# A two-block model kernel: other order of the first loads, and of jobs, splits and normalisation in its odd attention layer

### What does this kernel compute?

```python
for layer in range(2):                       # first block
    h = rmsnorm(x, norm_g[layer])
    if layer == 0:                           # even: convolution and attention
        u_val, u_gate, z_a, q, k, v, z_b = split(h @ e_w_in, 7 * 512)
        y = concat(conformer_conv(u_val, u_gate) * silu(z_a),
                   moba_attention(rmsnorm(q), rmsnorm(k), v) * silu(z_b))
    else:                                    # odd: compressed, selected, window and banded attention
        q_c, kc, vc, ks, vs, kw, vw, g_c, z_c, q_d, k_d, v_d, z_d = split(h @ o_w_in)
        kcmp = rmsnorm(silu(blocks(kc) @ k_w1 + k_b1) @ k_w2 + k_b2)   # 15 blocks of 32 tokens
        vcmp = silu(blocks(vc) @ v_w1 + v_b1) @ v_w2 + v_b2
        o_c = g0 * softmax_attention(q_c, kcmp, vcmp) + g1 * selected(q_c, ks, vs) + g2 * window(q_c, kw, vw)
        o_d = banded(q_d, k_d, v_d, sinks)
        y = concat(merge(o_c) * silu(z_c), merge(o_d) * silu(z_d))
    x = x + y @ w_out[layer]
for l in range(2):                           # second block
    x = x + 0.5 * swiglu(rmsnorm(x)); x = x + mixer(rmsnorm(x)); x = x + 0.5 * swiglu(rmsnorm(x))
return rmsnorm(x)
```

### What does the change do?

The first loads come in another order: x, the first gain row and the identity, two weight tiles, then parameters and further constants, then four weight tiles; ScalarE no longer waits for constants, because its epsilon is set by a memset. In the even layer the tiles of job 10 are split on ScalarE ahead of the head norms. In the odd layer the compression tiles stand at other places of the stream and are multiplied in single tiles between jobs; jobs 7, 11, 12 and 13 can be run one tile at a time; VectorE calls its hook after the normalisation of a step instead of before it; splits, banks and waits follow. Two output rows are split later.

```diff
         def _(sp):
             for t in range(NTT):
                 sp.dma_start(X[:, t, :], x_in[t * P:(t + 1) * P, :]).then_inc(sem("x_loaded"), 16)
-
-            sp.dma_start(CSTt[:, 0:CST_HEAD], csts[:, 0:CST_HEAD]).then_inc(sem("head_loaded"), 16)
-            sp.dma_start(PARt[:], params).then_inc(sem("head_loaded"), 16)
+            sp.dma_start(G[:], gains_in[0:1, :].broadcast_to([P, D])).then_inc(sem("head_loaded"), 16)
+            sp.dma_start(CSTt[:, 0:CST_FIRST], csts[:, 0:CST_FIRST]).then_inc(sem("head_loaded"), 16)
             for t in range(NSLOT):
+                if t == 2:
+                    sp.dma_start(PARt[:], params).then_inc(sem("params_loaded"), 16)
+                    sp.dma_start(CSTt[:, CST_FIRST:CST_HEAD], csts[:, CST_FIRST:CST_HEAD])\
+                      .then_inc(sem("params_loaded"), 16)
                 sp.dma_start(slot_of(t), stream[t]).then_inc(sem(f"w_loaded{t}"), 16)
...
         def _(act):
-            act.wait_ge(sem("head_loaded"), HEAD)
             act.wait_ge(sem("zeros_made"), 1)
...
             def even_layer(jb0, hn0, ph):
                 act.preload_act_table_set("natural_log_exp_and_others")
+                split_to(SPLIT["even"][2][10])
                 headnorms("even", hn0, [(i, 4 + i) for i in range(4)])
...
-    u += qd[:2] + wk + qd[2:] + [one(s(10)), one(s(4)), one(s(6)), one(s(11)), one(gates)] + wv
+    u += qd[:2] + [wk[1]] + qd[2:] + [one(s(10))]
+    u += [one(s(4)), one(s(6)), one(s(11)), one(gates)] + wk[2:] + wv
...
-ODD_BANKS = [0, 1, 2, 3, 0, 1, 2, 3, 3, 3, 3, 2, 2, 3]
+ODD_BANKS = [0, 1, 2, 3, 0, 1, 2, 1, 3, 2, 3, 2, 3, 2]
+ODD_WAITS = {4: 1, 5: 2, 6: 3, 7: 6, 8: 4, 9: 7, 10: 9, 11: 10, 12: 11, 13: 12}
+COMPRESSION_TILES = ((4, 7, 15, 16), (17, 18, 19, 20))
...
                 J(0)
                 J(1)
+                compress(0, (0,))
                 J(2)
-                compress(0)
+                compress(0, (1,))
                 J(3)
                 J(4)
-                folded(0)
                 J(5)
+                compress(0, (2,))
                 J(6)
+                compress(0, (3,))
                 headnorm("odd", hn0, 0, 5)
                 headnorm("odd", hn0, 1, 7)
                 pe.wait_ge(sem("job_out"), jb0 + 5)
                 headnorm("odd", hn0, 2, 0)
+                folded(0)
                 compress(1)
+                J(7, 0)
                 folded(1)
-                J(7)
+                J(7, 1)
...
                     elif s == 5:
                         pe.wait_ge(sem("sc_passed"), 1)
-                        J(11)
+                        J(11, 0)
                     elif s == 6:
                         compressed_turned()
-                    elif s == 7:
-                        J(12)
-                    elif s == 9:
-                        pe.wait_ge(sem("pct_copied"), 1)
-                        J(13)
+                        J(11, 1)
+                    elif s in (8, 9):
+                        if s == 8:
+                            pe.wait_ge(sem("pct_copied"), 1)
+                        J(12, s - 8)
+                    elif s in (10, 11):
+                        J(13, s - 10)
...
-            def attention(kind, pair_done, hook):
+            def attention(kind, pair_done, hook, hook_last):
...
-                    hook(s)
+                    if not hook_last:
+                        hook(s)
                     if 1 <= s <= n:
...
                         ins.then_inc(sem("p_made"), 1)
+                    if hook_last:
+                        hook(s)
...
                 attention("odd", hook)
+                row_hi(ph, 1)
                 row_hi(ph, 2)
```

More of the change, by code:

```diff
@@ L73 @@
 CST = Columns()
-for _name, _w in [("ident", P), ("ones", P), ("blk", P), ("swap", P), ("eps", 1), ("lneps", 1), ("kkb", 1),
+for _name, _w in [("ident", P), ("ones", P), ("blk", P), ("swap", P), ("lneps", 1), ("kkb", 1),
                   ("SU", CH), ("IU", CH), ("SL", CH), ("M2", CH)] + [(f"M{4 << i}", CH // 2) for i in range(INV_STEPS)] + [
@@ L78 @@
     CST.add(_name, _w)
+CST_FIRST = CST.at["ones"][0]
 CST_HEAD = CST.at["SU"][0]
@@ L97, in constants @@
     put("swap", (i // HD == j // HD) & ((i % HD + HD // 2) % HD == j % HD))
-    put("eps", np.full((P, 1), EPS))
     put("lneps", np.full((P, 1), LNX_EPS))
@@ L198, in odd_units @@
     qd = tiles_of(paired(s(9), 1), 0, 4)
-    u = [twice(s(1), 0), twice(s(1), 1), twice(s(2), 0), twice(s(2), 1)]
-    u += qd[:2] + wk + qd[2:] + [one(s(10)), one(s(4)), one(s(6)), one(s(11)), one(gates)] + wv
+    u = [twice(s(1), 0), twice(s(1), 1), twice(s(2), 0), twice(s(2), 1), wk[0]]
+    u += qd[:2] + [wk[1]] + qd[2:] + [one(s(10))]
+    u += [one(s(4)), one(s(6)), one(s(11)), one(gates)] + wk[2:] + wv
     u += [one(s(3)), one(s(5))] + tiles_of(paired(s(0), 1), 0, 4)
@@ L302, in jobs_of @@
     if kind == "odd":
-        return [F(0), F(2), F(4), F(10), F(12, 1), K(13, 0), K(13, 1)] + [F(i) for i in range(21, 35, 2)]
+        return [F(0), F(2), F(5), F(8), F(10, 1), K(11, 0), K(11, 1)] + [F(i) for i in range(21, 35, 2)]
     return [F(i) for i in range(0, 18, 2)] + [K(18, 0), K(18, 1), F(22), F(24)]
@@ L326, in split_plan @@
     return tiles, last, ready
-SPLIT_HOLD = {"odd": {2: 8, 4: 13, 5: 15, 6: 15}}
+SPLIT_HOLD = {"odd": {2: 9, 4: 13, 5: 14, 6: 14, 7: 17, 8: 19, 9: 21, 10: 23, 11: 25}}
 SPLIT = {kind: split_plan(kind) for kind in ("even", "odd", "mix")}
@@ L408, in build @@
         stat = sb("stat", 8)
+        eps = sb("eps", 1)
         G = sb("norm_gain", D)
@@ L459, in build, with row_of @@
         ROW_AT = (OUT_AT + 2 * D, OUT_AT + 4 * D, 4 * D)
-        def row_of(part, i):
-            o = ROW_AT[i % len(ROW_AT)] + part * D
+        def row_of(kind, part, i):
+            o = ROW_AT[(i + (2 if kind == "odd" else 0)) % len(ROW_AT)] + part * D
             return rounded[:, o:o + D]
@@ L678, in build @@
         HEAD = 16 * 2
+        PARAMS = 16 * 2
         CONSTS = 16 * 4
@@ L689, in gain @@
             def gain(n):
-                if n:
-                    pool.wait_ge(sem("xn_made"), 4 * n)
+                pool.wait_ge(sem("xn_made"), 4 * n)
                 pool.dma_start(G[:], gains_in[n:n + 1, :].broadcast_to([P, D])).then_inc(sem("gain_loaded"), 16)
-            gain(0)
+            pool.memset(eps[:], EPS)
             pool.memset(hpad[:, :, 0:CONV - 1], 0.0)
@@ L701, in _ @@
             pool.wait_ge(sem("x_loaded"), 16 * NTT)
+            pool.wait_ge(sem("head_loaded"), HEAD)
+            pool.wait_ge(sem("params_loaded"), PARAMS)
             pool.wait_ge(sem(f"w_loaded{NSLOT - 1}"), 16)
@@ L748, in three_passes, with job @@
                 return ins
-            def job(kind, tile0, jb0, n):
+            def job(kind, tile0, jb0, n, only=None):
                 first, tiles, tt = jobs_of(kind)[n]
@@ L755, in job @@
                 q = SPLIT[kind][0].index(first)
-                if kind == "odd" and n >= 7:
-                    pe.wait_ge(sem("job_out"), jb0 + n)
+                if only == 1:
+                    pass
+                elif kind == "odd" and n in ODD_WAITS:
+                    pe.wait_ge(sem("job_out"), jb0 + ODD_WAITS[n])
                 elif n >= 4:
@@ L763, in is_split @@
                     pe.wait_ge(sem("tile_lo"), tiles_before(phase) + q + i)
-                if n:
+                if n and tt is not None:
                     is_split(tiles)
                 if tt is None:
-                    for i in range(tiles):
-                        if n == 0:
-                            is_split(i + 1)
+                    for i in range(tiles) if only is None else (only,):
+                        is_split(i + 1)
                         u = (q + i) % RING
@@ L786, in job @@
                         i += r
-                ins.then_inc(sem("job_made"), 1)
+                if only != 0:
+                    ins.then_inc(sem("job_made"), 1)
             def headnorm(kind, hn0, i, bank):
@@ L861, in out_projection @@
                         for half in range(2):
-                            w = [row_of(part, i)[:, half * 512:(half + 1) * 512] for part in range(2)]
+                            w = [row_of(kind, part, i)[:, half * 512:(half + 1) * 512] for part in range(2)]
                             ins = three_passes(PS[:, 2 * t + half, :], y, w, i == 0, i == 7)
@@ L871, in even_layer @@
                     job("even", tile0, jb0, i)
+                pe.wait_ge(sem("params_loaded"), PARAMS)
                 for i in range(4):
@@ L912, in odd_layer, with compress @@
                 base = tile0
-                J = lambda i: job("odd", tile0, jb0, i)
-                def compress(kv):
+                J = lambda i, only=None: job("odd", tile0, jb0, i, only)
+                def compress(kv, parts=range(4)):
                     pe.wait_ge(sem("r_made"), kv + 1)
@@ L919, in compress @@
                         pe.wait_ge(sem("quarters_copied"), 1)
-                    for i in range(4):
```

(92 more changed lines are left out.)

### Where does the old version spend its time?

The page is one execution under the profiler, slowest core; times in us unless marked ns, Lnnn a source line. Parts: engine busy times, 40 slices in busy tenths (PEclk is TensorE's granted clock), DMA queues, the critical chain, the costliest instruction groups (busy, mean ns, idle before and its releaser), DMA issues.

```text
span 1468.1 us, 27862 instructions
## 1 busy us (share of the span) xinstructions
PE 1386.9 (94%) x10818; PEld 1192.5 (81%) x10818; DVE 948.0 (65%) x1429; ACT 790.4 (54%) x1272; POOL 9.9 (1%) x23
## 2 busy tenths in 40 slices
PE   6998898889999999999999999999999998899998
PEld 6986786767888879987788887888879987688886
DVE  4967727766565576856766566665667756765665
ACT  4545546555555555534555556555556543655554
POOL 1000000000000000000000000000000000000000
PEclk9999998989999999999999999999999999999999
DMA  8631454115656545401456554655545411465551
GB/s 330 229 124 64 158 201 158 59 43 182 205 176 198 183 154 190 144 3 60 165 193 192 194 174 161 211 197 187 183 161 184 146 31 46 137 208 196 175 195 62
DMA packets 62640, 229.75 MB, mean 156 GB/s; under 512 B 6992, under 2 KB 6992, under 8 KB 62304
## 3 DMA queue, kind: packets, MB, share of 16 engines
q1 hardware_dynamic: 60624, 219.71, 45.0%
q0 software_dynamic: 1936, 8.89, 1.8%
HBM read 227.53 MB, written 1.05 MB: 156 GB/s over the span
## 4 chain that ended last, share of the span: by engine, by line
PE 83%; DVE 8%; ACT 6%; issue 2%; DMA 1%; DVEq 0%; SPq 0%; ACTq 0%; PEldq 0%
PE PS L1053 23%; PE PS L747 22%; PE PS L1067 16%; PE PS L1055 11%; DVE w_lo L1882 1%; ACT arena L1412 1%; PE PS L735 1%; PE PS L1253 1%; PE PS L1259 1%; DVE out_operands L1904 1%; DVE x_res L1919 1%; PE PS L847 1%; PE PS L1221 1%; ACT arena L1498 1%; DVE arena L1964 1%
## 5 line engine op out<-in xcount | busy, mean ns | idle before, releaser
L1053 PE MATMUL PS<-hT_both,w_hi 128*128 128x512 f32 x1408 | 504.6, 401 | 2.6 <-DVE hT_both L1871 2.6
L1055 PE MATMUL PS<-hT_both,w_lo 128*128 128x256 f32 x1408 | 396.9, 282 | 0.0
L1053 PEld LDWEIGHTS PS<-hT_both,w_hi 128*128 128x128 f32 x1408 | 266.7, 189 | 69.1 <-issue 3.9
L747 PE MATMUL PS<-hT_both,w_hi 128*128 128x256 f32 x1456 | 269.6, 287 | 6.4 <-DVE hT_both L1871 2.8
L1055 PEld LDWEIGHTS PS<-hT_both,w_lo 128*128 128x128 f32 x1408 | 268.0, 190 | 3.1
L747 PEld LDWEIGHTS PS<-hT_both,w_hi 128*128 128x128 f32 x1456 | 230.1, 194 | 11.2 <-issue 8.5
L747 PE MATMUL PS<-hT_both,w_lo 128*128 128x256 f32 x728 | 207.5, 285 | 0.0
L2163 DVE TENSOR_TENSOR w_lo<-weight_ring,w_hi 128x1024 fp32r<-128x1024 f32 x176 | 207.2, 1219 | 0.1
L2169 DVE TENSOR_TENSOR w_lo<-weight_ring,w_hi 128x1024 fp32r<-128x1024 f32 x88 | 107.8, 1225 | 125.2 <-ACT w_hi L1655 125.2
L1646 ACT ACTIVATE w_hi<-weight_ring 128x1024 fp32r<-128x1024 f32 x176 | 175.4, 1045 | 0.0
L1882 DVE TENSOR_TENSOR w_lo<-weight_ring,w_hi 128x1024 fp32r<-128x1024 f32 x107 | 126.1, 1220 | 52.5 <-ACT w_hi L1436 52.3
(11 more groups left out here) (287 smaller groups left out, 1731.4 us busy)
## 6 DMA issues: line engine op xcount, KB each, us to landing
weight_ring<-in_stream SPq DMA_DIRECT2D x411, 512.0 KB, 4.5
norm_gain<-in_gains_in POOLq DMA_DIRECT2D x9, 512.0 KB, 3.9
consts<-in_csts POOLq DMA_DIRECT2D x1, 1864.0 KB, 10.1
arena<-in_taps_in SPq DMA_DIRECT2D x4, 384.0 KB, 3.9
arena<-in_bias_in POOLq DMA_DIRECT2D x1, 1152.0 KB, 11.6
x_res<-in_x_in SPq DMA_DIRECT2D x2, 512.0 KB, 4.0
lora<-in_lora_in POOLq DMA_DIRECT2D x2, 512.0 KB, 3.7
x_out<-yT SPq DMA_DIRECT2D x2, 512.0 KB, 2.6
```

The lines of the kernel that those rows point to most:

```text
L747: ins = pe.matmul(out, w[a], x[b], start=(start and i == 0), stop=(stop and i == 2))
L1053: pe.matmul(PS[:, b, :], Wh[:, u, k, :], HT2[:, k], start=(k == 0), stop=(k == KT - 1), skip_group_check=True)
L1055: ins = pe.matmul(PS[:, b, 0:T], Wl[:, u, k, :], Hh[:, k, :], start=False, stop=(k == KT - 1), skip_group_check=True)
```

### What were the times without the change?

| what | value |
|---|---|
| device time, median of 3 runs | 1467.41 us (1466.9 to 1473.41) |
| profiled execution | 1469.87 us, its span 1468.1 us |
| TensorE matmul busy | 1386.9 us (94%) |
| VectorE busy | 948.0 us (65%) |
| ScalarE busy | 790.4 us (54%) |
| chain that ended last | TensorE 83%, VectorE 8%, ScalarE 6%, issue 2%, DMA 1% |

### Faster or slower?

Change in run time: -1.1%.

The changed kernel took 1453.32 us (median of 5 runs, 1450.81 to 1457.18); the kernel before took 1467.51 us (median of 5, 1466.9 to 1473.41). By the medians that is 14.2 us less. The ratio on record, which is not that of these two medians, is 0.9885, with a 95% interval of 0.9857 to 0.9913; it would make the gain some 17 us. The profiled execution of the changed kernel took 1450.81 us (span 1449.0), the shortest of its five, and that of the kernel before 1469.87 us, above its median.

The account below looks back on a forecast made before the run. The prediction took TensorE to bound the kernel and added up the gaps in front of it: 4.7 (start) + 0.7 (even layer) + 10 (odd layer) = 15.4 us less, so 1452 us, range 1444 to 1460.

Parts of the forecast that it names:

- The start: Kernel start: squares begin near 5.5 us instead of 10.75, no longer waiting for the parameter load; 4.7 us gained.
- The even layer: 78 to 90 us, TensorE idle 1.3 us: splitting ahead of the head norms gives back about 0.7 us.
- The odd layer's sum: About 160 to 333 us: 9 us from idle time, 2 us from loading and clock, less 1 us: 10 us.
- The split of that sum: Odd layer: 9 us of 15.2 us idle time, 2 us from better loading of compression tiles and a steadier clock.
- The tail: End of the odd layer: output rows split later give 1 us away.
- The rival: Odd layer: compression tiles block the six-slot weight ring, TensorE starves, some 24 us new waits, near 1476 us; slower 0.02.
- the better loading: Odd layer: better loading of the compression tiles, with a steadier clock, gives 2 us together.

### Why was the prediction right, and which of its steps were off?

The prediction was 1452 us with a range of 1444 to 1460, and the kernel took 1453.32 us: about two thirds of the gain is made in the odd layer, which fell from 155.4 to 145.7 us, because VectorE normalises the scores before it splits weights (that alone made the old kernel 7.5 us faster by the ratio, 5.6 by the medians) and, on top of it, because half jobs cover steps in which TensorE would wait; some 4 to 5 us come from the start.

- **The start** was put at 4.7 us, from a first squaring that no longer waits for the parameters. Right: the first product of job 0 began 4.4 us earlier, 4.1 us earlier with the new loads alone, and those alone made the kernel 5.4 us faster by the ratio (0.9963, 0.9942 to 0.9983), 4.9 by the medians. The squares moved by 5.1 us, from 10.75 to 5.63 us; the rest went, as argued, to loads that still have to land: the identity came at 8.30 us.
- **The even layer** was put at 0.7 us of 1.3 us idle time ahead of job 10. Mis-sized: with the tiles split ahead of the head norms all of it went, 10.50 to 9.00 us in the two traces. No run changed this line alone, but from the end of job 9 to the odd layer's first product the four traces with it took 86.9 to 87.9 us, the three without it 88.8 to 89.5.
- **The odd layer's sum**, 10 us, came out (9.7 in the traces), and one part of its mechanism was right: the transposes' wait for normalised scores fell from 8.7 to 1.1 us. With the normalisation put behind VectorE's later work (its hook) again the layer took 153.7 us and the waits were back at 9.5 us; with jobs 11 to 13 whole again it took 154.1 us; with the normalisation first as the only change to the old kernel, 150.6 us. So in these traces normalising first is worth 4.8 us by itself, and the rest of the odd layer's change 4.9 us on top of it, but only 1.7 us without it. By the kernels' times the parts lean on each other still more: the changed kernel without normalising first took 1465.65 us, no less than the old one with the new loads alone (1464.78), so the rest bought nothing measurable without it, and normalising first was worth some 12 us on top of the rest.
- **The split of that sum was wrong.** The prediction took 9 us from idle time and left the clock a part of 2 us, without a working, though the stretches that it read stood at 0.92, 0.92 and 0.76. The idle time fell by 4.0 us only, 18.9 to 14.8; the other 5.7 us came from the same 1067 matmuls, whose granted clock rose from 0.93 to 0.98. That the two errors left the sum at 10 was luck. The clock of the layer goes with the change: it was 0.98 in both profiles that had the normalisation first and the half jobs, one of them of the slowest of its four runs, and 0.93 to 0.95 in all five that lacked one of them. How much of the 5.7 us is the change is less sure: the profiled execution of the changed kernel was its fastest, with 0.990 over the whole kernel, where its other four runs had 0.979 to 0.983. The Trainium skill has this loss in "TensorE: Matmul & The Clock Gate", section "HAM oscillation — how this bites in real kernels": there TensorE waits for the load of its next operand, its clock drops in the wait, and the next products start slow. Here it is other engines that it waits for, and the traces agree: behind a wait of 4.74 us, with jobs 11 to 13 whole, eight score products took 1.65 us instead of 0.93. Not every wait costs that: behind 2.94 us in the changed kernel the same products took 0.93.
- **The tail** was put at 1 us given away. It was 2.0 us: the output projection's wait for the last gated rows rose from 0.8 to 2.8 us. The later splits are not the only way there: with normalising first as the only change the same wait was 1.9 us. More was lost at a place that the prediction did not name, the attention step with job 10: that job waited 3.3 us for ScalarE's head norms and then took 8.2 us where 5.7 is usual, at a granted clock of 0.69. With the normalisation behind the hook that wait was 0.8 us.
- **The rival**, a slower kernel because compression tiles block the weight ring and TensorE starves, did not come: TensorE's wait for split tiles fell from 2.0 to 1.5 us, and the layer's chain of waits, which held a weight load of 6.85 us before, holds none now. But the better loading bought little either, 1.2 us up to the first scores. With job 7 run late and whole again that entry was 4.1 us longer, the next stretch 2.8 us shorter, and the time the same (ratio 0.9881, 0.9848 to 0.9914).

What stays open: how the 4.9 us are shared between the half jobs, the other banks and the earlier splits. Whole jobs 11 to 13 were tried in the new schedule only, where they leave two steps nearly bare and the splits at the halves' places, and half jobs were not tried in the old one; so what halving is worth by itself is not shown.

### What carries over to other kernels?

Price a wait of TensorE with what runs behind it: read the granted clock of the stretch beside its idle time, because here, in the two traces of the odd layer, the products' busy time fell by more as the clock rose (5.7 us) than the idle time did (4.0 us). On an engine that feeds TensorE, put the instruction that TensorE waits for first and the work for later second; one changed call made this layer 4.8 us shorter. Then cut the filler work so that each step has some of it: the Trainium skill says that interleaving stretches with different limits may pay ("Perfetto Trace Analysis", section "Optimization Strategy"). Here the same filler in whole jobs, at the first of the two steps of each, made the layer 6 to 8 us longer than in halves.

### What did the runs show of the hardware?

The first products of a stretch can run at little more than half speed while its granted clock reads 1.00. In the kernel before, TensorE's timeline shows where that ends, 4.6 us after the first product:

```profile
21.96 0.63 PE L747 MATMUL PS<-hT_both,w_hi 128*128 128x256 f32 x2
22.39 0.41 PE L747 MATMUL PS<-hT_both,w_lo 128*128 128x256 f32 x1
22.60 0.54 PE L747 MATMUL PS<-hT_both,w_hi 128*128 128x256 f32 x2
...
23.09 0.40 PE L747 MATMUL PS<-hT_both,w_hi 128*128 128x256 f32 x2
23.33 0.28 PE L747 MATMUL PS<-hT_both,w_lo 128*128 128x256 f32 x1
23.45 0.40 PE L747 MATMUL PS<-hT_both,w_hi 128*128 128x256 f32 x2
```

Two products take 0.63 us before, and 0.40 us after, a point at 22.6 us, and three follow each other in 0.64 us before and 0.36 us after; the clock reads 1.00 on both sides. In the changed kernel the products were at 0.40 us from 13.98 us on, 0.4 us after the first. This does not come from the new order of loads alone: jobs 0 to 9 took 57.85 us with the new loads alone, but 59.5 to 60.0 us in the traces of three other kernels with the same loads. So about 2 us of any difference between two single executions of this kernel can come from there. The Trainium skill warns in "TensorE: Matmul & The Clock Gate", section "Seeing it yourself", that the recorded clock events have been seen to be unreliable; this case agrees, with 0.63 us at a reading of 1.00.
